# The query and key projection of an mLSTM: rounded half first, four banks, sums at eviction

### What does this kernel compute?

```python
def first_block(x, norm_mix_g, w_in, ...):
        h = rmsnorm(x, norm_mix_g[l])
        proj = h @ w_in[l]
        (lru_x, lru_gate, m_qk, m_v, m_o, m_i, m_f,
         s_q, s_k, s_v, g_a, g_b, g_c) = jnp.split(proj, split_points, axis=-1)
...
        qk = jax.nn.silu(causal_dwconv(m_qk, conv_mlstm_w[l]))
        mq, mk = jnp.split(qk, 2, axis=-1)
...
def rmsnorm(x, g):
    xf = x.astype(jnp.float32)
    y = xf * lax.rsqrt(jnp.mean(xf * xf, axis=-1, keepdims=True) + EPS)
    return (y * g.astype(jnp.float32)).astype(x.dtype)
```

### What was edited?

The qk stage gets a mode of its own, "R". For each block of 128 rows of x, the two halves of x lie side by side as 512 columns, and the weights' high half meets both in one matmul for each of four channel blocks, each with a bank of its own (banks 2 to 5). The weights' low half then meets x's high half, into the left 256 columns. The order within a group of four blocks is all high passes, then all low passes; the waits for high and low follow it. Right and left halves of each bank are summed at eviction: ScalarE copies the right halves, VectorE adds the left and then multiplies by the scale. The scale's own matmuls go to bank 6 in place of bank 4, so the ifsv stage waits until that is copied, and the gates of the recurrence, in banks 4 and 5, wait for the eviction.

```diff
@@ count of pairs
-                self.pairs += {"W": 2, "S": 2, "F": 0, "I": 0}.get(mode, 1)
+                self.pairs += {"W": 2, "S": 2, "F": 0, "I": 0, "R": 1}.get(mode, 1)
@@ ScalarE
+            def qk_right():
+                act.wait_ge(sem.w_used, me.used)
+                for i in range(4):
+                    f(m_x[:, i, 3:], bank[2 + i][:, T:2 * T], ACT.Copy).then_inc(sem.qk_right, 1)
...
-            rep_out()
+            rep_out(6)
             load_row("final_norm_g")
             vectors()
             ahead_of_half("qk", 1)
+            qk_right()
             ahead_of("ifsv", "I")
@@ VectorE
+            def qk_in():
+                for i in range(4):
+                    dve.wait_ge(sem.qk_right, i + 1)
+                    tt(m_x[:, i, 3:], bank[2 + i][:, 0:T], m_x[:, i, 3:], ADD).then_inc(sem.qk_sum, 1)
+                for i in range(2):
+                    q = m_x[:, 2 * i:2 * i + 2, 3:]
+                    dve.wait_ge(sem.qk_sum, 2 * i + 2)
+                    tt(q, q, rep_2(), MUL).then_inc(sem.qk_in, 1)
...
             lru_conv()
-            scaled_in((m_x[:, 0:2, 3:], m_x[:, 2:4, 3:]), sem.qk_in, 1.0)
+            qk_in()
             ahead_of("ifsv", "I")
@@ TensorE, products
-                    if g >= FINE:
+                    if g >= FINE and mode != "R":
                         pe.wait_ge(low_sem(g), before(g))
...
-                    if by_tile or mode == "S":
+                    if by_tile or mode in "SR":
                         order = [(j, kt, t, both) for t in range(TT) for j, kt in tiles]
...
-                        if g < FINE and t == 0:
+                        if mode == "R" and t == 0:
+                            if g < FINE:
+                                pe.wait_ge(sem.first_high, 4 * g + kt + 1)
+                            else:
+                                pe.wait_ge(sem.w_high, g + 1 - FINE)
+                        elif g < FINE and t == (mode == "R"):
...
+                        if mode == "R" and g >= FINE and t == 1 and kt == tiles[0][1]:
+                            pe.wait_ge(low_sem(g), before(g))
...
-                        elif mode == "S":
+                        elif mode in "SR":
                             for i in range(4):
                                 ch = slice(i * P, (i + 1) * P)
+                                b = bank[i if mode == "S" else 2 + i]
                                 if t == 0:
-                                    ins = mm(bank[i][:, :], wh[:, j, ch], both_of(kt), s0, False)
+                                    ins = mm(b[:, :], wh[:, j, ch], both_of(kt), s0, False)
                                 else:
-                                    ins = mm(bank[i][:, 0:T], wl[:, j, ch], in_h, False, s1)
+                                    ins = mm(b[:, 0:T], wl[:, j, ch], in_h, False, s1)
@@ TensorE, order of stages
             products("lru", "C", fresh=True)
-            products("qk", "C", at={5: rep_made})
+            products("qk", "R", at={5: lambda: rep_made(6)})
+            pe.wait_ge(sem.rep_out, 1)
             products("ifsv", "I", width=264)
             pe.wait_ge(sem.lru_in, 2)
             products("vo", "T", at={4: if_rows})
+            pe.wait_ge(sem.qk_in, 2)
             lru_gates()
-            pe.wait_ge(sem.qk_in, 2)
             products("sqk", "C", at={4: mlstm_cols})
```

More of the change, by code:

```diff
@@ L200, in __init__ @@
         self.qk_in = new("qk_in")
+        self.qk_right = new("qk_right")
+        self.qk_sum = new("qk_sum")
         self.rep_made = new("rep_made")
```

### Where does the old version spend its time?

One profiled execution on the slowest core, in us unless ns is written; L12 is line 12 of the kernel. 1 busy time (PEld: TensorE's weight loads), 2 busy tenths in 40 slices (PEclk: granted clock), 3 DMA queues, 4 the chain that ended last, 5 costly groups with the idle time before them and its releaser, 6 DMA issues.

```text
span 747.8 us, 10384 instructions
## 1 busy us (share of the span) xinstructions
PE 739.8 (99%) x4282; PEld 648.3 (87%) x4282; DVE 523.7 (70%) x612; ACT 402.2 (54%) x508; POOL 49.7 (7%) x71
## 2 busy tenths in 40 slices
PE   9999999999999999999999999999999999999996
PEld 9988888889988888888899898789988988888885
DVE  6788946885766666656779998785758655556564
ACT  6678378544445545444653685673647443454442
POOL 0200002120000000000230200030003000000000
PEclk9999999999999999999999999999999999999999
DMA  9866365555565456665476436364065466555531
GB/s 338 285 224 226 129 241 209 170 172 166 185 210 169 170 176 197 220 200 211 153 217 203 167 115 225 117 237 165 18 214 166 158 222 225 174 198 188 162 123 57
DMA packets 73951, 138.41 MB, mean 185 GB/s; under 512 B 3884, under 2 KB 27952, under 8 KB 73776
## 3 DMA queue, kind: packets, MB, share of 16 engines
q1 hardware_dynamic: 72192, 132.69, 52.6%
q10 hardware_dynamic: 1712, 5.06, 1.9%
HBM read 136.69 MB, written 1.05 MB: 184 GB/s over the span
## 4 chain that ended last, share of the span: by engine, by line
PE 96%; DVE 2%; ACT 1%; DMA 1%; issue 0%; DVEq 0%; ACTq 0%
PE wide L2054 70%; PE bank L2054 24%; PE bank L2178 2%; DMA first_x<-in_first_x_dram 1%; DVE low L1300 0%; DVE arena L1561 0%; ACT arena L716 0%; DVE act_hl L1395 0%; ACT act_hl L716 0%; DVE xn L1789 0%; DVE x L1799 0%; DVE arena L1621 0%; DVE hid_l L1626 0%; DVE arena L1623 0%; DVE arena L1617 0%
## 5 line engine op out<-in xcount | busy, mean ns | idle before, releaser
L1300 DVE TENSOR_TENSOR low<-raw,high 128x2048 fp32r<-128x2048 f32 (+1 forms) x118 | 267.0, 2279 | 105.9 <-ACT high L716 101.2
L716 ACT ACTIVATE high<-raw 128x2048 fp32r<-128x2048 f32 (+1 forms) x133 | 234.5, 1782 | 121.7 <-PE wide L2054 95.7
L2054 PE MATMUL wide<-act_hl,high 128*128 128x256 f32 (+1 forms) x1184 | 240.6, 326 | 0.4 <-ACT high L716 0.4
L2054 PEld LDWEIGHTS wide<-act_hl,high 128*128 128x128 f32 x1184 | 198.4, 190 | 18.8 <-ACT high L716 0.7
L2054 PE MATMUL wide<-high,act_hl 128*128 128x512 f32 x528 | 170.1, 394 | 0.5 <-DVE act_hl L1395 0.3
L2054 PE MATMUL wide<-act_hl,low 128*128 128x256 f32 x832 | 160.9, 284 | 0.0
L2054 PEld LDWEIGHTS wide<-act_hl,low 128*128 128x128 f32 x832 | 128.3, 191 | 2.6
L2054 PEld LDWEIGHTS wide<-high,act_hl 128*128 128x128 f32 x528 | 99.1, 188 | 23.3 <-issue 1.7
L2054 PE MATMUL wide<-low,act_hl 128*128 128x512 f32 x264 | 102.9, 390 | 0.0
L2054 PE MATMUL bank<-high,hid_l 128*128 128x512 f32 x216 | 84.4, 391 | 0.3 <-DVE hid_l L1626 0.3
L2054 PE MATMUL bank<-low,hid_h 128*128 128x512 f32 x216 | 84.3, 390 | 0.0
(11 more groups left out here) (215 smaller groups left out, 681.6 us busy)
## 6 DMA issues: line engine op xcount, KB each, us to landing
raw<-in_w_ff_dram SPq DMA_DIRECT2D x32, 1024.0 KB, 5.3
raw<-in_w_in_dram SPq DMA_DIRECT2D x27, 1024.0 KB, 5.2
raw<-in_w_ffn_in_dram SPq DMA_DIRECT2D x44, 512.0 KB, 4.9
raw<-in_w_ffn_out_dram SPq DMA_DIRECT2D x11, 1024.0 KB, 6.5
raw<-in_w_xkv_dram SPq DMA_DIRECT2D x8, 1024.0 KB, 5.0
raw<-in_w_o_dram SPq DMA_DIRECT2D x4, 1024.0 KB, 5.0
raw<-in_w_out_dram SPq DMA_DIRECT2D x4, 1024.0 KB, 5.5
raw<-in_w_xq_dram SPq DMA_DIRECT2D x4, 1024.0 KB, 5.1
```

Of the source, the lines that this page charges most:

```text
L716: return act.activation(dst, src, func, **k)
L1300: tt(part(low, g), part(raw, g), f32(part(high, g)), SUB).then_inc(sem.low_by_dve, 1)
L2054: return pe.matmul(dst, lhs, rhs, start=start, stop=stop, skip_group_check=loose)
```

### How fast was the old version?

| | before |
|---|---|
| median of three runs | 749.49 us (749.34 to 749.6) |
| the profiled execution | 749.54 us, span 747.8 us |
| TensorE busy | 739.8 us (99%) |
| VectorE busy | 523.7 us (70%) |
| ScalarE busy | 402.2 us (54%) |
| granted TensorE clock | 0.999 |
| chain that ended last | TensorE 96%, VectorE 2%, ScalarE 1%, DMA 1% |

### What was expected?

It took TensorE, busy for 99% of the span, to bound the kernel. The value stage's 1.25 us delay swallows the matmul saving and diag wait: 749.5 + 1.25, predicted as 750.7 us, range 749.6 to 751.6.

### Did it help?

New time over old: 1.0016, so close to no change.

The changed kernel takes 750.95 us (median of 22 runs, 750.35 to 751.33) against 749.69 us for the kernel before (22 runs, 749.32 to 751.16): 1.26 us longer, a ratio of 1.0016 with a 95% interval of 1.001 to 1.0022. The profiled execution has a span of 749.4 us at a granted clock of 0.998; the profile before had 747.8 us at 0.999. This one profile is 1.6 us longer, of which some 0.3 us is its own: ScalarE's sums of squares, and all that hangs on them, begin 0.3 us later, when x has landed (21.31 after, 21.01 before; in another profile with the same matmuls it is 20.73). The times are taken from the runs, and the profile serves to show where the wait is.

What follows compares the result with a forecast made beforehand.

Steps and rivals of the forecast that it cites:

- TensorE gates the end and a wait there is paid in full: Whole kernel: a microsecond of wait added to TensorE is a microsecond of the run, unless a later wait swallows it.
- The later waits of TensorE that might have swallowed the loss: TensorE's later waits in the trace: claimed to add up to little over one microsecond, so nothing wins the delay back.
- the low half of the value weights had no room: VectorE, behind the eviction: low half ends near 36.5 instead of 35.17, so the value stage starts about 1.25 us late.
- the eviction would cost 2.5 to 2.7 us: VectorE's qk eviction: four half-width adds and two full multiplies take 2.5 to 2.7 us, against 1.28 before.
- the diagonal tile would be waited for: Qk stage: diag matmuls come about 0.75 us sooner, near 23.97; TensorE waits some 0.8 us for the second diag tile.
- 29.7 for the end of the stage: Qk stage on TensorE: with the saving and the diag wait it ends near 29.7 instead of 29.5.
- the new matmuls save about 0.4 us: Qk stage on TensorE: a block falls from 1.44 to 0.91 + 0.48 us, about 0.4 us for the stage.
- The opposite case: VectorE's multiplies or adds run well under their prices, the low half comes in time, the 0.4 us survives: 749.1 us.

### Why was the prediction right?

The main cause of the measured outcome, 1.26 us slower, is the longer eviction on VectorE (2.53 us in place of 1.20), which stands ahead of a low half that TensorE needs next. The forecast was 1.2 us slower, by this path.

- **That TensorE gates the end and a wait there is paid in full: right.** VectorE needs 1.33 us more for the eviction of the query and key sums (2.53 us against 1.20, from start to start), and the kernel loses 1.26 us. With the old matmuls kept and the old eviction done twice, VectorE needed 1.45 us more and the kernel lost 1.39 us (750.98 against 749.59 us). Nothing behind it won that back: from the start of the value stage to the end of the span it is 712.5 us before and 712.4 after. The later waits of TensorE that might have swallowed the loss were put at little over one microsecond; the trace before shows 0.8 us of them.
- **That the low half of the value weights had no room: right.** Before, it ended at 35.17 and its reader started at 35.32. Those 0.15 us were no margin at all: in the changed kernel, where TensorE does wait, its matmul also starts 0.15 us behind the end of the low half (34.54 plus 2.28 us is 36.82, and the start is 36.97). That is why nearly all of the added time came through. With that low half made ahead of the eviction, and all else as in the change, the kernel took 749.86 us, against 749.57 before, a difference that its interval (0.9993 to 1.0011) cannot tell from zero. Work off the critical path had become the path because of its place in VectorE's order, with VectorE busy for only 70% of the span.
- **That the eviction would cost 2.5 to 2.7 us: right.** It took 2.53 us: four half-width adds in 1.33 us and two full multiplies in 1.20.
- **That the diagonal tile would be waited for, and that this would not show in the end: right.** The wait was 0.64 us (0.8 was forecast). It hides under the later wait for the low half: with the two matmuls one block later it was gone, the later wait grew from 0.84 to 1.77 us, and the time was 751.06 us, against 750.95. So the forecast of 0.8 us, and that of 29.7 for the end of the stage (30.20 in the profile, of which 0.3 is that profile's later x), had no part in the time: taking away an earlier wait gains nothing while another engine sets the end of a later one.
- **That the new matmuls save about 0.4 us: right in kind, put a little high, and lost.** With both waits out of the way the same matmuls gave 749.03 us, 0.54 us less than before (interval of the ratio 0.9981 to 0.9999); in the trace the stage takes an estimated 11.73 us in place of 12.00, so about 0.3. This miss could not show in the forecast time either, since the wait swallowed the saving whatever its size. A 512-wide matmul takes 0.23 us and two 256-wide ones 0.24, so replacing sixty-four of the narrow ones by thirty-two of the wide is worth little.
- **The opposite case, that the eviction would be cheap and the low half in time, did not come about**; it was reached only by moving the low half, not by a cheaper eviction.

What stays open is the split of the last 0.83 us, between the kernel with only VectorE's order changed (749.86) and the one with the diagonal matmuls and ScalarE's order changed as well (749.03): those two moves were not run apart on top of it. The wait for the diagonal tile, 0.64 us in the changed kernel's profile, could account for most of it, but in the one profile of the kernel with only VectorE's order changed it cost only 0.2 us, so this is not shown.

### What carries over to other kernels?

When TensorE is never idle, look at each reader's margin, not at the other engines' busy shares: a low half that ended 0.15 us ahead of its reader, the same distance as when the reader waits for it, turned 1.33 us of added eviction into 1.26 us of run time. An eviction that nothing waits for soon belongs behind the operand that TensorE needs next; the same change with VectorE's eviction and ScalarE's copies moved behind that operand, and the diagonal matmuls one block later, was 0.54 us faster than before instead of 1.26 slower. Removing a wait buys nothing while a later one, whose end another engine sets, stands behind it.

### What was not expected of the hardware?

Half-width operations on VectorE cost little more than half of full-width ones here, though they are not of one kind (adds with one operand in PSUM, multiplies with both in SBUF). Four 128x256 adds out of PSUM ran in 1.33 us from start to start (0.33 each), and two 128x512 multiplies in 1.20 us (0.60 each), though each single add is recorded with 0.42 us and each multiply with 0.68, as they overlap. The Trainium skill, "VectorE: DVE Perf Modes", section "The TRN2 errata", states that an operation with a source in SBUF pays a fixed cost, and that many small tiles pay it each. It gives (N+151)/0.96 ns for one float32 tensor_tensor add, 424 ns for 256 elements (an estimate from that page), and the single add here agrees with it, at 0.42 us. In a row they cost less than that duration: they are spaced 0.33 us, only 0.03 us more than half of a full-width operation's 0.60. The sum of single durations would have been 4 x 0.42 + 2 x 0.68 = 3.04 us; the engine was held for 2.53.
